# A decoder layer on one chip: 64 rows on each of eight cores, or 128 rows on each of four

## The edit

The rewrite keeps the reference's arithmetic and the streaming of all weights, but each of four cores now takes 128 tokens. The stationary operand is 128 x 128. Weights are packed so that each 512-column block is accumulated over all its rows in a PSUM bank of its own, four 128x512 blocks to a slot. The ring has 12 slots. The memory tokens arrive transposed from the host, as do the 128 earlier tokens, and the memory projection is a plain fp32 product for each half of the 256 memory tokens.

```diff
-T = SEQ // NCORES
-RING = 16
+WORKERS = 4
+T = SEQ // WORKERS
+PIECES = 4
+SLOT = PIECES * BANK
+RING = 12
+KS = KT // PIECES
...
-            def wide(n, k, left, banks, first, last):
-                pe.wait_ge(*loaded(n))
-                for c in range(2):
-                    for half in range(2):
-                        col = half * SLOT // 2 + c * BANK
-                        mm = nc.tensor.matmul(banks[c][half * T:half * T + T, :], left, slot(n)[:, col:col + BANK],
-                                              start=first, stop=last)
-                mm.then_inc(s_used[n % RING], 1)
+            def slot_products(n, ks, left, bk, first, last):
+                pe.wait_ge(*loaded(n))
+                for i, k in enumerate(ks):
+                    mm = nc.tensor.matmul(bk[:, :], left(k), slot(n)[:, quarter(i)], start=k == first, stop=k == last)
+                mm.then_inc(s_used[n % RING], 1)
+            def column_block(n, tiles, left, bk):
+                for s in range(tiles // PIECES):
+                    slot_products(n + s, range(PIECES * s, PIECES * s + PIECES), left, bk, 0, tiles - 1)
...
+            for s in range(KS):                      # keys and values: own rows, then the earlier rows
+                n = S_KV + s
+                for i in range(4):
+                    k = 4 * s + i
+                    nc.tensor.matmul(bank[2][:, :], row(k), slot(n)[:, quarter(i)], start=k == 0, stop=k == KT - 1)
+                for i in range(4):
+                    k = 4 * s + i
+                    mm = nc.tensor.matmul(bank[3][:, :], halo_t[:, k, :], slot(n)[:, quarter(i)], start=k == 0, stop=k == KT - 1)
...
-                    for mt in range(MT):
-                        hi, lo = (m[:, k % 2, mt * P:mt * P + P] for m in (mem_hi, mem_lo))
-                        for i, (rows, w) in enumerate(((hi, w_hi), (lo, w_hi), (hi, w_lo))):
-                            mm = nc.tensor.matmul(xkv_bank[c][mt][:, :], rows, w[:, j % SPLITS, :],
+            def memory_products(n, s, banks):
+                pe.wait_ge(*loaded(n))
+                for mt in range(MT):
+                    for i in range(4):
+                        k = 4 * s + i
+                        mm = nc.tensor.matmul(banks[mt][:, :], mem_t[:, k, mt * P:mt * P + P], slot(n)[:, quarter(i)],
+                                              start=k == 0, stop=k == KT - 1)
+                mm.then_inc(s_used[n % RING], 1)
...
+            for i in range(FB):                      # FB = 11 blocks of 512 hidden columns
+                n = S_FFN + 2 * KS * i
+                for s in range(KS):
+                    slot_products(n + s, range(4 * s, 4 * s + 4), row, bank[i % 2], 0, KT - 1)
+                if i:
+                    hidden_transposed(i - 1)
+                column_block(n + KS, KT, row, bank[2 + i % 2])
+            for c in range(QUARTERS):                # QUARTERS = 4 blocks of 512 output columns
+                for s in range(FB):
+                    slot_products(S_DOWN + FB * c + s, range(4 * s, 4 * s + 4), lambda k: hid_t[:, k, :], bk,
+                                  0, 4 * FB - 1)
...
-    res = run_bass_kernel_spmd(_PROGRAM[0], in_maps, core_ids=list(range(NCORES)))
+    res = run_bass_kernel_spmd(_PROGRAM[0], in_maps, core_ids=[2 * w for w in range(WORKERS)])
```

More of the change, by code:

```diff
@@ L73 @@
[L73 to L98, removed]
@@ L154, in build_program @@
[L154 to L163, removed]
+        h = put("h", [P, D])
@@ L164, in build_program @@
+        x_t = put("x_t", [P, KT, P])
+        junk_last = over("junk_last", "x_t", 0, [P, D])
+        halo_t = put("halo_t", [P, KT, P])
+        halo_sq = put("halo_sq", [P, KT, P])
+        mem_t = over("mem", "halo_t", 0, [P, KT, NMEM])
+        hid_t = over("hid_t", "halo_t", 0, [P, FB * PIECES, P])
+        q = put("q", [P, NQ, HD])
+        kx_rows = over("kx_rows", "q", 0, [P, MT, XW])
+        q_t = put("q_t", [P, NQ // 2, P])
+        kx = over("kx", "q_t", 0, [P, XH, NMEM])
         k_own = put("k_own", [P, NKV, 2, HD])
@@ L165, in build_program @@
         k_halo = put("k_halo", [P, NKV, 2, HD])
+        vx = over("vx", "k_own", 0, [P, MT, XW])
+        k_t = put("k_t", [P, NKV, KEYS])
+        xq = over("xq", "k_t", 0, [P, XH, P])
+        xq_t = over("xq_t", "k_t", 2 * KB, [P, XH, P])
         v_own = put("v_own", [P, NKV, HD])
         v_halo = put("v_halo", [P, NKV, HD])
[L168 to L171, removed]
@@ L192, in build_program @@
[L192 to L196, removed]
+        attn_t = put("attn_t", [P, 2 * PIECES, P])
+        probs = put("probs", [P, WAVE, KEYS])
+        probs_t = put("probs_t", [P, 2, WAVE, P])
+        mem_sq = over("mem_sq", "probs", 0, [P, KT, NMEM])
+        merged_t = over("merged_t", "probs_t", 0, [P, KT, P])
@@ new lines, in build_program @@
+        cc = put("cc", [P, 2, BANK])
+        conv_t = over("conv_t", "cc", 0, [P, CT, P])
+        xp = over("xp", "cc", 0, [P, XH, NMEM])
+        silu = over("silu", "cc", 0, [P, 2, BANK])
+        conv_v = put("conv_v", [P, 2, BANK])
+        conv_tmp = over("conv_tmp", "conv_v", 0, [P, CT, P])
+        xp_t = over("xp_t", "conv_v", 0, [P, XH, MT, P])
+        hid = over("hid", "conv_v", 0, [P, 2, BANK])
+        cb = put("cb", [P, 2, BANK])
+        xo_t = over("xo_t", "cb", 0, [P, XH, P])
@@ new lines, in build_program @@
+        g_rows = over("g_rows", "cb", 0, [QUARTERS, BANK + QUARTERS * P])
+        conv_halo = put("conv_halo", [P, BANK])
+        v_t = put("v_t", [P, CT, TAPS - 1 + P])
+        rope_tmp = over("rope_tmp", "v_t", 0, [P, 4, NQ, HALF])
+        sg_attn = put("sg_attn", [P, D])
+        y = over("y", "sg_attn", 0, [P, D])
+        sg_conv = put("sg_conv", [P, D])
+        junk = over("junk", "sg_conv", 0, [P, D])
+        g_final = over("g_final", "sg_conv", 0, [P, D])
+        consts = put("consts_s", [P, CONSTS])
@@ new lines, in build_program @@
+        params = put("params_s", [P, PARAMS])
+        ones = put("ones", [P, P])
+        halo_sum = put("halo_sum", [P, P])
+        halo_var = put("halo_var", [P, P])
+        halo_r = put("halo_r", [P, P])
+        wide_tmp = put("wide_tmp", [P, P])
+        halo_h = put("halo_h", [P, PIECES, 2, TAPS - 1])
+        soft = put("soft", [P, 5, WAVE])
+        row_max, neg_max, row_sum, sink_exp, inv_sum = (soft[:, i, :] for i in range(5))
+        xsoft = put("xsoft", [P, 4, XH])
+        sq = put("sq", [P, 4, QUARTERS])
@@ L197, in build_program @@
+        small = put("small", [P, 24])
         assert base + used_bytes[0] <= nc.sbuf_usable_end, (base + used_bytes[0], nc.sbuf_usable_end)
@@ L229, in build_program @@
         s_halo = sem("halo_loaded")
-        s_mem = [sem(f"mem_loaded{i}") for i in range(MT)]
+        s_mem = sem("mem_loaded")
         s_consts = sem("consts_loaded")
@@ L427, in _ @@
-            pe.wait_ge(s_halo_t, 4)
-            pe.wait_ge(s_rms, 1)
-            for s in range(S_CONV - S_KV):
+            for c in range(4):
+                rows_transposed(c)
+            for s in range(KS):
+                pe.wait_ge(s_xt, s + 1)
+                slot_products(S_Q + s, range(4 * s, 4 * s + 4), row, bank[0], 0, KT - 1)
+            pe.wait_ge(s_ones, 1)
+            pe.wait_ge(s_hred, 1)
+            nc.tensor.matmul(bank[4][:, 0:P], ones[:, :], halo_sum[:, :], start=True, stop=True).then_inc(s_hsum, 1)
@@ L477, in _ @@
-            mm.then_inc(s_qkT, 1)
-            for s in range(S_GA - S_CB):
-                narrow(S_CB + s, range(2 * s, 2 * s + 2), BANK, row, bank[0])
-            pe.wait_ge(s_qk_t, 2)
-            pe.wait_ge(s_pads, 1)
-            pe.wait_ge(s_cc_out, 1)
-            pe.wait_ge(s_v, 1)
-            pe.wait_ge(s_ch_out, 1)
-            for j in range(QH // 2):
-                for half in range(2):
+                if k == 7:
+                    pe.wait_ge(s_rope, 1)
+                    pe.wait_ge(s_kv, 1)
+                    for j in range(2):
+                        transpose4(bank[1 + j], lambda b: q[:, 8 * j + 2 * b:8 * j + 2 * b + 2, :].rearrange("p a d -> p (a d)")
+                                   ).then_inc(s_qT, 1)
@@ L492, in _, with scores @@
+                if k == 11:
+                    pe.wait_ge(s_rope, 2)
+                    transpose4(bank[3], lambda b: k_halo[:, b, :, :].rearrange("p a d -> p (a d)")).then_inc(s_kT, 1)
+                    pe.wait_ge(s_qt, 1)
+                    transpose4(bank[1], lambda b: k_own[:, b, :, :].rearrange("p a d -> p (a d)")).then_inc(s_kT, 1)
+            def scores(w):
+                for j in range(4):
                     for e in range(2):
-                        bk = bank[(1, 7, 2, 3)[2 * e + j // 2]]
@@ L525, in _ @@
-            pe.wait_ge(s_sga, 2)
-            for k in range(KT):
-                wide(S_GC + k, k, row(k), bank[4:6], k == 0, k == KT - 1)
-            pe.wait_ge(s_probs_t, 4)
-            heads = probs_t[:, :, :, :, :].rearrange("p c (e j) a t -> p c e j a t", e=2)
-            for half in range(2):
```

(233 more changed lines are left out.)

1006 lines of the change are left out of this document (346 added, 660 removed).

## The program it belongs to

```python
n = rms_norm(h, g_mix)
q, k, v, cb, cc, ch, ga, gc = split(n @ w_in)          # widths 1024 256 256 1024 1024 1024 2048 2048
y_attn = sliding_window_sink_attention(rope(q), rope(k), v, sinks) @ w_attn_o   # window 128
y_conv = gated_short_conv(ch, cb, cc, conv_w) @ w_conv_o                        # 3 taps over cc*ch
h = h + (sigmoid(ga) * y_attn + sigmoid(gc) * y_conv) @ w_out
mem_n = rms_norm(mem, g_mem)                            # 256 memory tokens
h = h + memory_cross_attention(rms_norm(h, g_xattn), mem_n, w_xq, w_xkv, w_xo)  # 4 heads of 128
h = h + swiglu(rms_norm(h, g_ffn), w_gate_up, w_down)   # D_FF = 5632
return rms_norm(h, g_final)
```

## Where the time went without the edit

| what | value |
|---|---|
| time, median of 3 runs (lowest to highest) | 801.72 us (800.06 to 803.8) |
| the profiled execution, span of its slowest core | 799.0 us |
| PE busy | 573.6 us (72%), 2662 matmul records |
| VectorE (DVE), ScalarE (ACT) busy | 88.6 us, 69.9 us |
| DMA | 264.96 MB, mean 332 GB/s |
| last stretch 780 to 800 us | DMA share 0.23, PE 10.16 us busy |
| last load seen by PE until end of the output store | from 785.6 us to 799.0 us |

### Its profile

How to read it: one execution, slowest core, us unless ns; L and a number is a source line. 1 busy time by engine, 2 the same in 40 slices (tenths; PEclk the granted TensorE clock), 3 DMA queues, 4 the chain that set the end, 5 groups by cost and what they waited for, 6 DMA issues and landing times.

```text
span 799.0 us, 6911 instructions; the slowest of 8 cores (793.7 to 799.0 us)
## 1 busy us (share of the span) xinstructions
PE 573.6 (72%) x2662; PEld 224.5 (28%) x2662; DVE 88.6 (11%) x195; ACT 69.9 (9%) x134; POOL 0.2 (0%) x4
## 2 busy tenths in 40 slices
PE   4798897667679999765986656666566667656665
PEld 1242232123138734223421212112112232112112
DVE  1203002102027711011100000000000000000001
ACT  2003010202024401002100000000000000000000
POOL 0000000000000000000000000000000000000000
PEclk9999999999999999998899999999999999999998
DMA  8999999999999999999999999999999999999992
GB/s 260 345 342 340 328 346 340 341 341 336 345 340 337 342 338 341 343 342 338 334 346 345 334 333 344 341 343 334 339 341 343 337 325 348 341 343 333 339 336 101
DMA packets 37571, 264.96 MB, mean 332 GB/s; under 512 B 4258, under 2 KB 4898, under 8 KB 5540
## 3 DMA queue, kind: packets, MB, share of 16 engines
q1 hardware_dynamic: 37104, 264.00, 97.2%
q10 hardware_dynamic: 436, 0.53, 0.3%
HBM read 263.99 MB, written 0.52 MB: 331 GB/s over the span
## 4 chain that ended last, share of the span: by engine, by line
SPq 73%; DMA 13%; PE 10%; issue 2%; DVE 1%; ACT 1%; DVEq 0%; ACTq 0%
SPq L339 72%; DMA ring<-weights 13%; PE bank L570 5%; PE bank L377 2%; PE bank L389 1%; SPq L346 1%; PE bank L647 0%; PE bank L553 0%; SPq L332 0%; PE bank L402 0%; PE bank L536 0%; PE bank L711 0%; ACT L854 0%; PE bank L641 0%; PE bank L634 0%
## 5 line engine op out<-in xcount | busy, mean ns | idle before, releaser
L402 PE MATMUL bank<-ring,x_t 128*64 128x512 f32 (+1 forms) x960 | 209.7, 562 | 106.5 <-DMA ring<-weights 102.8
L402 PEld LDWEIGHTS bank<-ring,x_t 128*64 128x64 f32 x960 | 70.3, 137 | 237.8 <-issue 234.6
L377 PE MATMUL bank<-ring,hid_t 128*64 128x512 f32 x344 | 86.2, 621 | 44.8 <-DMA ring<-weights 44.7
L377 PE MATMUL bank<-ring,x_t 128*64 128x512 f32 x256 | 61.6, 601 | 32.6 <-DMA ring<-weights 32.5
L377 PEld LDWEIGHTS bank<-ring,hid_t 128*64 128x64 f32 x344 | 25.4, 139 | 104.8 <-issue 104.8
L377 PEld LDWEIGHTS bank<-ring,x_t 128*64 128x64 f32 x256 | 18.4, 136 | 74.4 <-issue 74.4
L454 PE MATMUL bank<-ring,x_t 128*64 128x512 f32 x128 | 29.2, 597 | 5.0 <-DMA ring<-weights 5.0
L377 PE MATMUL bank<-ring,merged_t 128*64 128x512 f32 x112 | 26.0, 598 | 8.6 <-DMA ring<-weights 8.1
L570 PE MATMUL bank<-w_hi,mem_hi 128*128 128x512 f32 x64 | 27.1, 424 | 1.7 <-DVE w_lo L1031 1.7
L570 PE MATMUL bank<-w_lo,mem_hi 128*128 128x512 f32 x64 | 25.7, 401 | 0.0
L570 PE MATMUL bank<-w_hi,mem_lo 128*128 128x512 f32 x64 | 25.7, 401 | 0.0
(11 more groups left out here) (186 smaller groups left out, 297.7 us busy)
## 6 DMA issues: line engine op xcount, KB each, us to landing
ring<-weights SPq DMA_DIRECT2D x247, 1024.0 KB, 33.6
mem_rows<-mem_rows SPq DMA_DIRECT2D x2, 1024.0 KB, 33.1
x_halo<-x_halo SPq DMA_DIRECT2D x1, 1024.0 KB, 12.4
h<-x_own SPq DMA_DIRECT2D x1, 512.0 KB, 6.2
ring<-weights SPq DMA_DIRECT2D x1, 512.0 KB, 32.3
ring<-weights SPq DMA_DIRECT2D x2, 256.0 KB, 27.5
out_folded<-y SPq DMA_DIRECT2D x1, 256.0 KB, 2.1
out_folded<-y ACTq DMA_DIRECT2D x1, 256.0 KB, 2.3
```

The lines of the kernel that those rows point to most:

```text
L377: mm = nc.tensor.matmul(banks[c][half * T:half * T + T, :], left, slot(n)[:, col:col + BANK], start=first, stop=last)
L402: mm = nc.tensor.matmul(bk[half * T:half * T + T, 0:width], left(k), slot(n)[:, col:col + width], start=k == 0, stop=k == KT - 1)
```

## Expected

The prediction took PE, no longer the weight stream (800 us), to bound the kernel: 915 us full-width products + 15 convolution's earlier rows + 25 transposes + 25 small products + 35 start, end and waiting chains = 1015 us, range 975 to 1070.

## Measured

Slower: a run takes 37.7% more time than it did.

The changed kernel took 1103.69 us (median of 3 runs, 1103.67 to 1103.87) against 801.72 us before: 1.377 times as long, 95% interval 1.374 to 1.380. The profiled execution has a span of 1102.1 us on its slowest core.

The account below looks back on a forecast made before the run.

Parts of the forecast that it names:

- The direction: Whole kernel: slower than before by over 0.5%, given 0.96; within 0.5% 0.01, faster by over 0.5% 0.03.
- The bound moves to PE and the loads are hidden: Whole kernel: PE's 915 us of products exceed the weight stream's 800 us, so PE binds and loads are mostly hidden.
- 1040 full-width products at 0.842 to 0.925 us, say 915 us: PE's 128-row products: 992 weight blocks, 16 for earlier tokens, 32 for the second memory half; 876 to 962 us.
- the sentence that a lower clock would add little with a busy PE: Granted clock: a lower one, like 0.82 beside sparse work, would add time, but little was expected with PE busy.
- 15 + 25 + 25 us for the other work of PE: PE: convolution's earlier rows 15 us, some 200 transposes 25 us, scores, heads and other small products an estimated 25 us.
- 35 us for start, end and chains in which PE waits: Start, end, and the normalisation and softmax chains in which PE waits: about 35 us added.
- A lower granted clock belongs to sparse work: Granted clock: the kernel before's 0.82 was read as going with sparse work; no time was added for it.
- The rival: a lone full-width product takes only half: Full-width products at half cost: PE some 550 us, stream binds, end about 785 us; faster by over 0.5% given 0.03.

## Review

### Why the prediction was wrong

The direction and the move of the bound to PE held, and the size did not: 1015 us were forecast, with a range up to 1070, and 1103.7 measured.

The main cause of the slowdown: each core now has 128 rows, so that every 128x512 block of weights needs the whole array by itself, where the kernel before ran two blocks side by side for 64 rows. PE's busy time rose from 573.6 to 1081.9 us and took the place of the weight stream as the bound: PE is busy for 98% of the span and the weight queue is down from 97.2% to 71.3%. Leaving out 440 of the 1040 full-width products brought the time to 836.1 us with the queue back at 93.2%, while the old program on four cores took 799.1 us, as on eight. With all weights zero the changed kernel took 994.4 us: 193 of the 302 us are PE's work at a full clock, and 109 us are a lowered clock.

- *The bound moves to PE and the loads are hidden.* Right. PE has 20 us without work, and none of its longer waits is for weights.
- *1040 full-width products at 0.842 to 0.925 us, say 915 us.* The count was exact. Their time was 1017 us, 0.978 us each, beyond the upper end of what was put in. This is the step that failed, and within it the sentence that a lower clock would add little with a busy PE. A product takes 0.86 us at a granted clock of 1.00 and 1.05 us at 0.81, and the changed kernel goes back and forth between the two for most of its span: 0.89 in the mean. With all weights zero the clock stayed at 0.99, the same products took 911 us, and the kernel 994.4 us. So the term was right for a full clock, and the lowered clock, 36% of the slowdown, was put at next to nothing. These products came out 102 us above the forecast, more than the whole miss of 89 us.
- *15 + 25 + 25 us for the other work of PE.* Measured 65 us, in part by luck: by their own rows the convolution's earlier rows took 17 us, the transposes 31 and the rest 35, and 18 of these 83 us ran beside other products.
- *35 us for start, end and chains in which PE waits.* Measured 20 us, 8.3 of them before the first product and 8.2 behind the last: the rewrite puts other products between the links of most chains, and PE waited there for only 3.6 us. This error went the other way.
- *A lower granted clock belongs to sparse work.* That was read from one window of the kernel before, 0.82 beside a PE busy for little more than half. It was the wrong lesson, as that 0.82 is a mean. Smaller windows of the same core show 1.00 until 372 us, and then a fall to 0.50, the lower level, in and behind a stretch where PE did nothing (us; busy time and count of PE, PEld, DVE, ACT, POOL; clock, DMA share, GB/s):

```profile
368.00:372.00 4.00, 2.26 (x18) 1.04 (x14) 0.23 (x1) 0.86 (x2) 0.00 (x0) 1.00 1.00 336
372.00:376.00 4.00, 0.00 (x0) 0.00 (x0) 1.30 (x4) 2.30 (x5) 0.00 (x0) 0.60 1.01 332
376.00:380.00 4.00, 2.83 (x13) 2.48 (x13) 0.19 (x1) 0.60 (x1) 0.00 (x0) 0.50 0.98 352
```

In the changed kernel the clock is 0.81 in stretches where PE has no gap at all. The trace of the kernel before had this 0.81 too, on two cores whose rows the forecast did not use: cores 2 and 3 were at 0.81 from 400 to 500 us, the other six at 1.00. Core 2, then core 0:

```profile
400.00:500.00 100.00, 79.70 (x283) 22.46 (x284) 3.15 (x9) 4.14 (x5) 0.00 (x0) 0.81 1.00 337
...
400.00:500.00 100.00, 67.35 (x286) 20.34 (x282) 2.98 (x8) 2.91 (x5) 0.00 (x0) 1.00 1.00 340
```

With the stream as the bound this cost nothing: core 2 has a span of 797.3 us, between the 793.7 and 799.0 us of the others.

- *The rival: a lone full-width product takes only half.* It takes 0.86 us at a full clock, so this did not come about.

The Trainium skill, in TensorE: Matmul & The Clock Gate, Part 1, describes a current limit that takes the clock to 13/16, which would be 0.8125, and depends on the operands' values, with zeros not setting it off. The 0.81 of the windows and the 0.99 with zero weights agree. It also says that one or two busy cores of a die never trip it; here the measurement differs: launched on two cores, the changed kernel showed 0.897 and 0.899 and took 1093.9 us. What else ran on the chip then isn't in the traces.

### What to carry to other kernels

Before giving a core more rows, ask who is the bound afterwards: here rows that filled the idle half of the array doubled PE's work per byte of weights, in a kernel where PE already needed 72% of the stream's time. Read the granted clock on all cores of the trace, and open a window whose mean lies between two levels into smaller ones. When the forecast puts PE without gaps on real values, price its products at both clocks that the trace shows, here 0.86 and 1.05 us, and take the range from the two. Repeating the row tile, splitting the products or going from four cores to two did not bring the clock back here; a run with zero operands tells how much of the time the clock is.

### What the runs showed of the hardware

- The granted clock of a fully busy PE went back and forth between 1.00 and 0.81, with much the same mean on all four cores (0.887 to 0.891) and with two cores launched (0.898). The first two cores changed at the same moments, and so did the last two, but not the pairs with each other. One core alone was not tried, and what else ran on the chip isn't in the traces.
- The values of the weights matter: the mean was 0.99 with zeros and 0.89 with real ones, under the same instructions. But real values do not bring the fall by themselves: with every second product left out (PE busy for 133 of 200 us) the feed-forward stage ran at 0.99, and in the kernel before two cores were at 0.81 and six at 1.00 from 400 to 500 us, with the same weights on all eight.
- The fall to the lower level is another matter. Where the changed kernel sums the squares of the memory tokens in 64 products of one column each, from 309 to 320 us, the clock was 0.50 from 312 to 324 us, and with zero weights it was 0.51 over 10 us of the same stage.
- In the convolution stage, with real values and a full PE, the clock stayed at 1.00 for 60 us on all four cores, and again on two. The window of the changed kernel's slowest core (us; busy time and count of PE, PEld, DVE, ACT, POOL; clock, DMA share, GB/s):

```profile
88.00:148.00 60.00, 60.00 (x219) 22.04 (x215) 0.00 (x0) 2.17 (x4) 0.00 (x0) 1.00 0.61 217
```

This stage alternates four full-width products that share a row tile with four products of 32 columns side by side. Neither the repeated row tile nor narrower products alone brought the clock up elsewhere (1100.1 and 1111.4 us), so why this stage is spared stays open; the two together were not tried. The stage is also a little less dense: its eight products take 4.63 us, where four full-width products and one more for the four side by side would take 5 times 0.86, or 4.3 us.
- A core's stream did not gain from silent neighbours: over the span of the kernel before 332 GB/s with four cores launched and 331 GB/s with eight.
